# Convolution taps accumulated in SBUF instead of PSUM, and the end of the seventh channel tile moved into attention

### What does this kernel compute?

```python
proj = u @ w_in[l]
c_q, c_kv, k_r, conv_in, gate_logits = jnp.split(proj, SPLITS, axis=-1)
...
attn = _mla_attention(q_n, q_r, k_n, k_r, v).reshape(B, L, N_HEADS * V_DIM) @ w_o_attn[l]

a, b = jnp.split(conv_in, 2, axis=-1)
c = a * jax.nn.sigmoid(b)
c = lax.conv_general_dilated(
    c, conv_w[l][:, None, :].astype(c.dtype), window_strides=(1,),
    padding=[(CONV_PAD, CONV_PAD)], dimension_numbers=('NWC', 'WIO', 'NWC'),
    feature_group_count=D_CONV) + conv_b[l]
c = jax.nn.silu(_layernorm(c, conv_ln_g[l], conv_ln_b[l]))
conv = c @ w_conv_out[l]
...
h = h + (g_a * attn + g_c * conv) @ w_out[l]
```

### What does the change do?

The taps of all channel tiles now accumulate in SBUF (`acc`), and the last odd tap is no longer a special case; `combine` reads both accumulators from SBUF. For tile 6, tap 28 is done between two steps of VectorE's start of the first pair of heads, and taps 29 and 30 with the combine in the handover in that pair's first half, ahead of tile 7's first tap. TensorE no longer waits for the convolution before it computes the values of the first pair, since the taps use no PSUM.

```diff
--- before.py
+++ after.py
@@ -111,7 +111,6 @@
 EARLY_HEADS = 4
 PAIR_TAPS = 8
 FIRST_TAPS = 1
-LAST_ODD = TAPS - 2
 
 SB0 = 16512
 Z0 = SB0 + 36352
@@ -924,9 +923,7 @@
 
 
                 half = (k if isinstance(k, int) else r) % 2
-                in_psum = not (isinstance(tile, int) and tile == KD - 1)
-                a = psum[:, 2 + half, 0:SPAN] if in_psum else acc[:, half, 0:SPAN]
-                out = acc[:, 1, 0:SPAN] if in_psum and isinstance(k, int) and k == LAST_ODD else a
+                a = acc[:, half, 0:SPAN]
                 j = tile if isinstance(tile, int) else None
                 def pick(x, lo_, n_):
                     return x[:, ds(tile, 1), lo_:lo_ + n_] if j is None else x[:, j:j + 1, lo_:lo_ + n_]
@@ -943,7 +940,7 @@
                     ins = nc.vector.tensor_scalar(a, src, w, None, ALU.mult)
                 else:
                     dve.wait_ge(tap_done, before - 1)
-                    ins = nc.vector.scalar_tensor_tensor(out=out, in0=src, scalar=w, in1=a, op0=ALU.mult, op1=ALU.add)
+                    ins = nc.vector.scalar_tensor_tensor(out=a, in0=src, scalar=w, in1=a, op0=ALU.mult, op1=ALU.add)
                 ins.then_inc(tap_done, 1)
 
             def combine(tile, done):
@@ -952,9 +949,8 @@
                 def out(lo_, n_):
                     return (cs[:, ds(tile, 1), lo_:lo_ + n_].rearrange("p a n -> p (a n)") if not isinstance(tile, int)
                             else cs[:, tile, lo_:lo_ + n_])
-                even = acc[:, 0] if isinstance(tile, int) and tile == KD - 1 else psum[:, 2]
-                nc.vector.tensor_tensor(out=out(0, T_PROMPT), in0=even[:, 0:T_PROMPT], in1=acc[:, 1, 0:T_PROMPT], op=ALU.add)
-                nc.vector.tensor_tensor(out=out(T_PROMPT, T_SAMPLE), in0=even[:, ACC_SAMPLE:ACC_SAMPLE + T_SAMPLE],
+                nc.vector.tensor_tensor(out=out(0, T_PROMPT), in0=acc[:, 0, 0:T_PROMPT], in1=acc[:, 1, 0:T_PROMPT], op=ALU.add)
+                nc.vector.tensor_tensor(out=out(T_PROMPT, T_SAMPLE), in0=acc[:, 0, ACC_SAMPLE:ACC_SAMPLE + T_SAMPLE],
                                         in1=acc[:, 1, ACC_SAMPLE:ACC_SAMPLE + T_SAMPLE], op=ALU.add).then_inc(conv_done, 1)
 
             def conv_part(tile, c):
@@ -1005,14 +1001,21 @@
                 conv_step(i, (0, "first glu", 1, 2, "second glu", 3))
 
             dve.wait_ge(glu_ready, KD)
-            with dve.Fori(3, 7) as tile:
+            with dve.Fori(3, 6) as tile:
                 for c in range(4):
                     conv_part(tile, c)
+            for c in range(3):
+                conv_part(6, c)
+            for k in range(24, 28):
+                tap(6, k, 6 * TAPS + k)
 
 
             LAST = KD - 1
 
             def conv_handover():
+                for k in range(29, TAPS):
+                    tap(6, k, 6 * TAPS + k)
+                combine(6, LAST * TAPS)
                 dve.wait_ge(conv_done, LAST)
                 for k in range(FIRST_TAPS):
                     tap(LAST, k, LAST * TAPS + k)
@@ -1133,7 +1136,7 @@
                     else:
                         o_split_lo(1), L_tails(p, hh, 2), L(p, hh, 5)
                         taps(2, 3)
-            start_pair(0)
+            start_pair(0, lambda step: tap(6, 28, 6 * TAPS + 28) if step == 1 else None)
             rolled(dve, PAIRS, pair_step, peel=1, last=1)
 
 
@@ -1618,7 +1621,6 @@
             queries(0, 0, 1)
             pe.wait_ge(qr_cos, 1)
             keys(0, 0)
-            pe.wait_ge(conv_done, KD - 1)
             values(0, range(4))
             rolled(pe, PAIRS, pair_step, peel=1, last=1)
```

### Where does the old version spend its time?

One profiled execution on the slowest core, in us unless ns is written; L12 is line 12 of the kernel. 1 busy time (PEld: TensorE's weight loads), 2 busy tenths in 40 slices (PEclk: granted clock), 3 DMA queues, 4 the chain that ended last, 5 costly groups with the idle time before them and its releaser, 6 DMA issues.

```text
span 1322.1 us, 18548 instructions
## 1 busy us (share of the span) xinstructions
PE 1283.1 (97%) x7181; PEld 1110.5 (84%) x7181; DVE 650.9 (49%) x743; ACT 461.4 (35%) x681; POOL 428.8 (32%) x244
## 2 busy tenths in 40 slices
PE   5999999999999999989999999999999999999996
PEld 4888888888889888878888888888888888888885
DVE  4116999999977777783732131111111233343334
ACT  5234211222266665643521341222222322233335
POOL 1453222233342333327322222222222222222234
PEclk8999999999999999999999999999999999999998
DMA  5222222333211011023352212222222121112112
GB/s 181 73 64 65 64 63 64 100 110 105 87 45 28 20 33 44 20 91 106 102 201 92 64 49 63 61 60 62 61 62 63 64 79 64 64 64 64 64 48 96
DMA packets 123907, 96.17 MB, mean 73 GB/s; under 512 B 9695, under 2 KB 106013, under 8 KB 123852
## 3 DMA queue, kind: packets, MB, share of 16 engines
q1 hardware_dynamic: 121548, 89.12, 22.4%
q10 hardware_dynamic: 2304, 6.29, 1.2%
HBM read 85.96 MB, written 9.44 MB: 72 GB/s over the span
## 4 chain that ended last, share of the span: by engine, by line
PE 86%; issue 4%; DVE 4%; ACT 3%; POOL 2%; DMA 1%; SPq 0%; ACTq 0%; POOLq 0%; DVEq 0%
PE psum L317 54%; PE psum L1671 23%; PE psum L1547 3%; PE psum L1577 2%; POOL wlo L304 1%; PE psum L1512 1%; PE psum L1435 1%; PE psum L1559 1%; DMA xt<-in_x_prompt 1%; ACT junk L823 1%; DVE ptlo L1038 1%; DVE negmax L1026 1%; DVE olo L1103 1%; PE psum L1678 0%; ACT uhi L506 0%
## 5 line engine op out<-in xcount | busy, mean ns | idle before, releaser
L304 POOL TENSOR_TENSOR wlo<-raw,whi 128x1024 fp32r<-128x1024 f32 (+2 forms) x144 | 335.4, 2329 | 724.2 <-ACT whi L299 724.0
L299 ACT ACTIVATE whi<-raw 128x1024 fp32r<-128x1024 f32 (+2 forms) x144 | 146.7, 1018 | 293.1 <-PE psum L1671 207.0
L946 DVE SCALAR_TENSOR_TENSOR psum<-cs,convw,psum 128x799 f32<-128x799 f32 x196 | 189.4, 1046 | 0.0
L1229 DVE TENSOR_TENSOR hidlo<-hid,hidhi 128x1536 fp32r<-128x1536 f32 x32 | 82.1, 2566 | 169.8 <-ACT hidhi L801 169.8
L317 PE MATMUL psum<-uhi,whi 128*128 128x512 f32 x592 | 152.3, 338 | 0.8 <-POOL wlo L304 0.8
L317 PE MATMUL psum<-uhi,wlo 128*128 128x512 f32 x592 | 152.9, 339 | 0.0
L317 PE MATMUL psum<-ulo,whi 128*128 128x512 f32 x592 | 152.6, 339 | 0.0
L1671 PE MATMUL psum<-whi,hidhi 128*128 128x512 f32 x384 | 149.4, 389 | 0.0
L1671 PE MATMUL psum<-whi,hidlo 128*128 128x512 f32 x384 | 149.4, 389 | 0.0
L1671 PE MATMUL psum<-wlo,hidhi 128*128 128x512 f32 x384 | 149.4, 389 | 0.0
L1239 DVE SCALAR_TENSOR_TENSOR hid<-psum,rbc 128x768 f32 (+1 forms) x32 | 30.6, 958 | 216.6 <-PE psum L317 216.6
(11 more groups left out here) (227 smaller groups left out, 2078.3 us busy)
## 6 DMA issues: line engine op xcount, KB each, us to landing
raw<-in_w_in SPq DMA_DIRECT2D x38, 512.0 KB, 3.9
raw<-in_w_mlp_in SPq DMA_DIRECT2D x32, 512.0 KB, 4.1
raw<-in_w_mlp_out SPq DMA_DIRECT2D x32, 512.0 KB, 3.5
gates<-gout ACTq DMA_DIRECT2D x16, 384.0 KB, 2.3
gin<-gates SPq DMA_DIRECT2D x16, 384.0 KB, 3.1
raw<-in_w_o_attn SPq DMA_DIRECT2D x8, 512.0 KB, 4.0
raw<-in_w_conv_out SPq DMA_DIRECT2D x8, 512.0 KB, 3.9
raw<-in_w_out SPq DMA_DIRECT2D x8, 512.0 KB, 3.5
```

The costliest lines, as they stand in the source:

```text
L299: nc.scalar.activation(whi[:, c % 2, 0:w], raw[:, c % 4, 0:w], ACT.Copy).then_inc(hi_ready, 1)
L304: gp.tensor_tensor(out=wlo[:, c % 2, 0:w], in0=raw[:, c % 4, 0:w], in1=whi[:, c % 2, 0:w].bitcast(F32), op=ALU.subtract).then_inc(lo_ready, 1)
L946: ins = nc.vector.scalar_tensor_tensor(out=out, in0=src, scalar=w, in1=a, op0=ALU.mult, op1=ALU.add)
L1229: nc.vector.tensor_tensor(out=hidlo[c % 2][:, :, :], in0=hid[:, ds(i * 8 + 2 * c, 2), :], in1=hidhi[c % 2][:, :, :].bitcast(F32), op=ALU.s ...
```

### How long did it take before?

| | before |
|---|---|
| median of 3 runs | 1324.19 us (1322.81 to 1324.71) |
| the profiled execution's own time | 1323.88 us |
| its span in the trace | 1322.1 us |
| mean granted TensorE clock | 0.993 |
| TensorE busy | 1283.1 us (97%) |
| VectorE busy | 650.9 us (49%) |
| ScalarE busy | 461.4 us (35%) |
| GpSimd busy | 428.8 us (32%) |
| GpSimd's low parts of weights (line 304) | 335.4 us, 144 instructions, mean 2329 ns |
| taps of tiles 0 to 6, in PSUM (line 946) | 189.4 us, 196 instructions, mean 1046 ns |

### What did the forecast say?

VectorE's taps, then its rotary queries, were taken to bound the kernel: 368 - 4.2 + 67 = 431 us, so attention starts about 60 us later; plus 1 to 3 us, less 1 us, gives 1324 + 61 = 1385 us, range 1370 to 1398.

### What happened to the run time?

New time over old: 1.0364, so slower.

The changed kernel takes 1372.31 us (median of ten runs) against 1323.76 us for the kernel before, measured beside it: a ratio of 1.0364, 95% interval 1.0353 to 1.0375. It is slower by 48.6 us. Three of the changed kernel's ten runs lay in a slower state, at 1395.7 to 1397.6 us, and the ratio leaves them out. The profiled execution took 1372.6 us, with a span of 1370.8 us.

A forecast was written before the change was run, and what follows sets the result against it.

The forecast's parts named there:

- VectorE had 3.4 us to spare at the end of the taps, and nothing beyond that is hidden: Before attention's rotary queries: VectorE idles 3.36 us, all it has to spare; TensorE waits for any further delay.
- The work moved behind that point takes 4.2 us out of the stage: Tap stage before attention: three taps and one combine move behind the rotary queries' start, about 4.2 us less.
- the move alone would gain nothing: Start of attention: moving three taps and a combine gains nothing alone, since the path there runs over ScalarE.
- Collisions cost 67 us: Tap stage: two-SBUF-operand taps take turns with GpSimd, busy 71.1 us, about 4 us of it excepted; VectorE ends 67 us later.
- 1 to 3 us for the work put there: First pair of heads in attention: the work put into it costs 1 to 3 us more.
- 1 us for a wait that falls away: Attention's first pair: 1 us of waiting for GpSimd's rotary product falls away.
- The clock: TensorE's granted clock, 1.00 before, could sink after the new idle time; allowed for only in the range.
- The engines interleave, and it is not slower: Tap stage rival: GpSimd stretches VectorE only a little, 3.36 us spare and 4.2 us moved swallow it; 1324 us, same 0.03.

### Why was the prediction right, and where its sizes were off?

**Main cause.** Moving the convolution's accumulators from PSUM to SBUF made each of about 200 taps an instruction with two tensors read from SBUF, and such an instruction and a GpSimd instruction that reads SBUF don't run at the same time. With taps that read the accumulator from PSUM and wrote it to SBUF the kernel took 1323.5 us and the slowest tap 1048 ns; with taps that read it from SBUF and wrote it to PSUM it took 1373.39 us and the slowest tap 3200 ns. The changed kernel takes 1372.31 us, the kernel before 1323.76.

The Trainium skill, "SBUF — State Buffer", section "Who interferes with whom", has this rule: a VectorE instruction with two SBUF inputs contends with a GpSimd instruction that reads SBUF, and not with one that only writes. The runs agree on both halves: GpSimd's full-width writes of 0.96 us beside the same taps left them at a mean of 1043 ns.

**VectorE had 3.4 us to spare at the end of the taps, and nothing beyond that is hidden: right.** It idled 3.36 us before the rotary queries, with which attention begins, and the whole slowdown arrived there: it began them at 418.72 us instead of 371.31, 47.4 us later, and the span grew by 48.7.

**The work moved behind that point takes 4.2 us out of the stage: right.** With all taps in SBUF but nothing moved the kernel took 1375.99 us, with the move as well 1372.31. The 3.7 us between them fit the three taps and the combine, put at 4.2 us. The prediction also said that the move alone would gain nothing. That was not tried with the seventh tile in PSUM: with the move alone, for which that tile had to go to SBUF, the kernel took 1328.59 us, and there a low part of 1.85 us was held for 5.39 us and TensorE waited 3.7 us for it.

**Collisions cost 67 us: right in kind, too large.** The prediction charged VectorE with nearly all of the 71.1 us that GpSimd is busy while the taps run. In the trace 200 taps have a mean of 1288 ns and a median of 1040, which is 49.6 us; the first two taps of each tile, the combines and VectorE's low parts of the latents lost 11.3 us in the same way (their time less their shortest), of which 1.9 us was there before the change. That makes 59 us. Two things account for most of the difference. Where a low part of 2.41 us collided in full (21 of them), VectorE's instruction grew by about 2.15 us (a tap from 1.04 to 3.19) and not by 2.41. And five low parts ran partly beside a product of the gated units, which reads PSUM, and cost VectorE only 1.1 to 1.8 us each; one of them had been held until that product began and took 7.04 us in all.

**Not foreseen: the first two taps get faster, but collide as well.** They read one tensor only, and from SBUF to SBUF they take 0.69 and 0.63 us instead of 1.11 and 1.04 us, 5.8 us over seven tiles. The Trainium skill, "VectorE: DVE Perf Modes", section "Why PSUM operands drop a tier", says that the doubled mode for one source needs both of VectorE's SBUF read ports, so that an operand in PSUM excludes it; by that rule, the trace agrees (0.63 against 1.04 us for the same 799 elements). Four of these taps met GpSimd, and that took 5.5 us back (part of the 11.3 above): one of 0.69 us lasted 2.77 us beside a low part. With GpSimd only writing, two first taps that met a write still took 1.33 and 1.02 us. So it is not only instructions with two SBUF tensors that collide.

**The sum.** 59 us of collisions, less 5.8, 4.2 and 3.36, is 45.6 us; VectorE also entered the stage 0.7 us later, which makes 46.3 of the 47.4 measured. Another 1.3 us came behind that point, where the prediction had allowed 1 to 3 us for the work put there, less 1 us for a wait that falls away. The predicted 1385 us was therefore 12.7 us too high, mainly by two terms of one step, the 8 us of collisions too many and the 5.8 us of faster first taps left out. The measured time lay in the range of 1370 to 1398 us, near its lower end.

**Not foreseen: GpSimd waits too.** The prediction charged only VectorE. TensorE waited 7.6 us for late low parts, 6.8 of it at one low part shortly before the 23.7 us in which it waited for VectorE's rotary queries. VectorE set the time there, so this wait should have cost little; it is read from the trace and was not tried.

**The clock.** TensorE's clock, left to the range, did sink: the granted clock was 0.50, its lower level, from 405 to 419 us, while TensorE had been idle since 396 us, and 0.57 in its first 7 us afterwards, then 1.00. TensorE was busy 8.9 us longer in all. By an estimate from those rows about 3 us of it lay in the 7 us at 0.57, where attention begins, and the rest in stretches where VectorE's taps set the time. As only 1.3 us were lost behind the start of the rotary queries, little of it can have reached the end.

**"The engines interleave, and it is not slower": fell.** An instruction that meets the other engine's is held for nearly the whole of it: a single tap of 1.04 us took 2.71 us beside a low part of 1.84 us.

**What stays open.** In the changed kernel 24 of the 26 low parts of 1024 columns were held for 0.8 us at most. Two were held for 4.6 and 5.1 us, until a product that reads PSUM, and one of 768 columns for 6.6 us, until the end of a tile. With the low parts cut to 64 columns most of those that met a run of taps waited for the end of the run. What decides at the end of a tap who goes next was not found.

### What carries over to other kernels?

Before an accumulator is moved between PSUM and SBUF, count how many tensors the VectorE instruction then reads from SBUF, and add up what GpSimd's SBUF reads take in the same stretch: if VectorE is full there, most of that time is the price (59 of 71 us here). Keep one operand of a dense VectorE stream in PSUM; where the instruction reads only one tensor, SBUF to SBUF can be the faster form (0.63 against 1.04 us), as long as no GpSimd instruction runs beside it, not even a write. A long unbroken run of two-read instructions can instead starve GpSimd, so its small operations on TensorE's path need watching as well.

### What did the runs show of the hardware that was not expected?

- GpSimd's share of the waiting has no bound of one instruction. A sum of 1.85 us took 25.35 us, and a low part of 0.32 us took 19.66 us, each until VectorE's run of two-read taps ended. The Trainium skill, "SBUF — State Buffer", section "Summary: rules for kernel authors", says that the instruction that issues second blocks until the first is finished. These waits were longer than that, they spanned up to a tile of taps, and the measurement decides here.
- Because of it, taking away most of GpSimd's work beside the taps (64 columns of 1024 computed) made the kernel slower, 1382.46 us against 1372.31: VectorE's taps were back at a mean of 1051 ns, and TensorE waited 47.9 us for tiny low parts instead.
- A GpSimd write of 128x1024 takes 0.95 us, beside dense two-read taps or not. A first tap of a tile (one tensor, SBUF to SBUF) beside such a write took 1.33 us instead of 0.69.
